# Scores of a hybrid attention step read straight from the split Q and K tiles, two halves in turn

### What does this kernel compute?

```python
# A, one block of 128 queries; q, k: (b, s, head, c = 2 halves, 32)
sc = jnp.einsum("bqhcd,bkhcd->bhcqk", qblk, k).astype(jnp.float32) * scale
sc = jnp.where(kpos[None, :] <= qpos[:, None], sc, -jnp.inf)
p = jax.nn.softmax(sc, axis=-1)
pd = p[:, :, 0] - lam * p[:, :, 1]
out = jnp.einsum("bhqk,bkhd->bqhd", pd.astype(v.dtype), v)
# C: softmax over the keys of three (window, dilation) patterns, merged
...
y = jnp.concatenate([a, b, c], axis=-1) @ w_out
return x + rms_norm(y, ln_post)
```

### What was edited?

Scores read the split tiles directly. There are two sets of QH, QL, KH, KL, for even and odd pairs. The second set and `v_a` lie where the stacks were. All stores to DRAM and stack loads are gone with their semaphores. A product takes the 32 rows (A) or 64 rows (C) of its head and half out of the tiles; per chunk of 512 keys there are three, QH x KH, QH x KL, QL x KH (the fourth part product, QL x KL, is no longer made). In A both halves' banks are waited for first, and then each of the three products is made for half 0 and half 1 in turn. POOL's splits wait for the scores of the pair two before (pair 1 for the end of the projection). The masks are loaded in stage 1, in the last two tiles; `v_a` is issued right after the projection, ahead of the wait for the gate stores.

```diff
-        stack = [[at(f"stack{s}{i}", [P, S], F32R) for i in range(4)] for s in range(2)]
+        QH, QL = [None, at("QH1", [P, S], F32R)], [None, at("QL1", [P, S], F32R)]
+        KH, KL = [None, at("KH1", [P, S], F32R)], [None, at("KL1", [P, S], F32R)]
+        v_a = at("v_a", [P, NQ, W_BR])
...
-        KH, KL = at("KH", [P, S], F32R), at("KL", [P, S], F32R)
+        KH[0], KL[0] = at("KH0", [P, S], F32R), at("KL0", [P, S], F32R)
...
+        def pair_scored(p):
+
+            u = UNITS.index((2 * p + 1, NQ - 1))
+            return ITEM_NO["s", u, 1 if p < 2 else 0] + 1
...
-                if step - 10 in SPLIT_AT and SPLIT_AT.index(step - 10) % 2:
-                    store_pair(0, SPLIT_AT.index(step - 10) // 2)
+                if step == (NT - 2) * KT + 2:
+                    sp.wait_ge(wl_done, NT - 2)
+                    sp.dma_start(mask_a[:], a["c_mask_a"]).then_inc(mask_in, 16)
+                if step == (NT - 1) * KT + 2:
+                    sp.wait_ge(wl_done, NT - 1)
+                    sp.dma_start(mask_c[:], a["c_mask_c"]).then_inc(late_in, 16)
...
-            load_stack(0, 0, FIRST, first_stack)
-            sp.dma_start(mask_a[:], a["c_mask_a"]).then_inc(mask_in, 16)
-            load_stack(0, FIRST, S)
+            for j in range(2):
+                sp.wait_ge(nat_out_done[j], 16 * 4)
+            sp.dma_start(v_a[:], nat_out["va"]).then_inc(va_in, 16)
             gates_stored(sp)
-            sp.dma_start(v_a[:], nat_out["va"]).then_inc(va_in, 16)
-            load_stack(1)
-            sp.dma_start(mask_c[:], a["c_mask_c"]).then_inc(late_in, 16)
             for u in range(NU + 1):
                 h, q = UNITS[u] if u < NU else (8, 0)
-                if q == NQ - 1 and h in (0, 2, 4):
-                    store_pair(h // 2 + 1, 0)
-                    store_pair(h // 2 + 1, 1)
-                if q == 1 and h >= 1 and h + 1 < 8:
-                    load_stack(h + 1)
...
-                if p >= 1 and i == 0:
-                    pool.wait_ge(qk_out, stored(p - 1))
+                if p == 1 and i == 0:
+                    pool.wait_ge(proj, ALL_CHUNKS)
+                if p >= 2 and i == 0:
+                    pool.wait_ge(scored, pair_scored(p - 2))
...
                 high, low = ((QH, QL), (KH, KL))[i // 2]
+                high, low = high[p % 2], low[p % 2]
...
-                    act.wait_ge(qk_out, stored(3))
+                if k >= 6:
+                    act.wait_ge(scored, pair_scored(2))
...
-                sl = stack[h % 2]
-                if u == 0:
-                    pe.wait_ge(first_stack, 16 * 4)
-                if u == FIRST // P or (q == 0 and h >= 1):
-                    pe.wait_ge(stack_in[h % 2], stacked(h))
-                for c in range(2 if h < HA else 1):
-                    it = ("s", u, c)
+                qh, ql, kh, kl = (t[h // 2 % 2] for t in (QH, QL, KH, KL))
+                cq = slice(q * P, (q + 1) * P)
+                if q == 0:
+                    pe.wait_ge(split_done, 4 * (h // 2 + 1))
+                its = [("s", u, c) for c in range(2 if h < HA else 1)]
+                for it in its:
                     keep_free(pe, it)
-                    out = score_bank(it)
-                    for k0 in range(0, w, 512):
...
+                width = DKA if h < HA else DHC
+                for k0 in range(0, w, 512):
+                    ck_ = slice(k0, min(w, k0 + 512))
+                    for a_, b_ in ((qh, kh), (qh, kl), (ql, kh)):
+                        for it in its:
+                            r0 = width * (len(its) * (h % 2) + it[2])
+                            ins = pe.matmul(score_bank(it)[:, ck_], a_[r0:r0 + width, cq], b_[r0:r0 + width, ck_],
+                                            start=(a_ is qh and b_ is kh), stop=(a_ is ql))
+                            if a_ is ql and ck_.stop == w:
+                                ins.then_inc(scored, 1)
```

More of the change, by code:

```diff
@@ L183, in build @@
         v_base = top[0]
-        v_a = at("v_a", [P, NQ, W_BR])
+        top[0] += 2 * 4 * S
         wo = [at("wo0", [P, 2, D], F32R)]
@@ L233, in build @@
         top[0] = nat_base
[L234 removed]
+        QH[0], QL[0] = at("QH0", [P, S], F32R), at("QL0", [P, S], F32R)
         assert top[0] <= p_end
@@ L341, in build @@
         misc_out = sem("misc_out")
-        qk_out = sem("qk_out")
-        first_stack = sem("first_stack")
-        stack_in = [sem(f"stack_in{i}") for i in range(2)]
         va_in, vc_nat_in = sem("va_in"), sem("vc_nat_in")
@@ L438, in build @@
         EARLY_MIX = 2
-        FIRST = 2 * P
-        def stacked(hh):
-            return 16 * sum(4 if x < HA else 3 for x in range(hh % 2, hh + 1, 2))
-        def stored(p):
-            return 16 * sum(6 if x < 2 else 4 for x in range(p + 1))
+        def pair_scored(p):
+            u = UNITS.index((2 * p + 1, NQ - 1))
+            return ITEM_NO["s", u, 1 if p < 2 else 0] + 1
         def keep_free(eng, it):
```

44 lines of the change are left out of this document (removed).

### What does the profiler show before the change?

One profiled execution on the slowest core, in us unless ns is written; L12 is line 12 of the kernel. 1 busy time (PEld: TensorE's weight loads), 2 busy tenths in 40 slices (PEclk: granted clock), 3 DMA queues, 4 the chain that ended last, 5 costly groups with the idle time before them and its releaser, 6 DMA issues.

```text
span 931.5 us, 11456 instructions
## 1 busy us (share of the span) xinstructions
PE 709.3 (76%) x4192; PEld 573.2 (62%) x4192; DVE 522.5 (56%) x845; ACT 334.9 (36%) x729; POOL 285.7 (31%) x195
## 2 busy tenths in 40 slices
PE   4799899999599886896137841877556259979996
PEld 4699898888488765785024521454444256668885
DVE  5646664665385674635237650696834478655222
ACT  6522322313022311211016721676637366652111
POOL 4034455465164553353004201421131262000000
PEclk9999999999799999798558775889878579979999
DMA  7443668966877877656445424332314261812231
GB/s 241 168 150 105 197 199 270 311 205 191 274 259 250 293 218 229 208 177 250 141 142 169 151 93 148 111 102 67 108 53 151 83 187 41 69 1 94 95 107 70
DMA packets 87277, 148.44 MB, mean 159 GB/s; under 512 B 14131, under 2 KB 57955, under 8 KB 87222
## 3 DMA queue, kind: packets, MB, share of 16 engines
q1 hardware_dynamic: 68790, 80.60, 29.0%
q0 software_dynamic: 18432, 67.12, 21.8%
HBM read 124.47 MB, written 23.26 MB: 159 GB/s over the span
## 4 chain that ended last, share of the span: by engine, by line
PE 46%; DMA 28%; DVE 9%; SPq 5%; POOL 4%; issue 4%; ACT 3%; another core or an unknown queue 0%; DVEq 0%; ACTq 0%; POOLq 0%
PE ps L1809 7%; DMA ka_d<-KL 7%; PE ps L1810 6%; PE ps L1811 6%; DMA kc<-in_w_out 4%; DMA TMP<-gate_d 4%; PE ps L1873 4%; PE ps L1945 3%; PE ps L1946 3%; PE ps L1947 3%; DMA kbuf<-in_cache_a_k,index 3%; DMA stack<-kc_d 3%; PE ps L1784 2%; DMA stack<-ka_d 2%; DMA kc_d<-KL 2%
## 5 line engine op out<-in xcount | busy, mean ns | idle before, releaser
L1809 PE MATMUL ps<-xh,wh 128*128 128x344 f32 x576 | 199.5, 346 | 1.5 <-DVE xl L1220 1.5
L1810 PE MATMUL ps<-xl,wh 128*128 128x344 f32 x576 | 189.4, 329 | 0.0
L1811 PE MATMUL ps<-xh,wl 128*128 128x344 f32 x576 | 189.0, 328 | 0.0
L1277 DVE TENSOR_TENSOR prod<-kbuf,qrep 128x1024 f32<-128x1024 f32 x64 | 86.9, 1357 | 99.9 <-DMA kbuf<-in_cache_a_k,index 99.4
L1809 PEld LDWEIGHTS ps<-xh,wh 128*128 128x128 f32 x576 | 112.8, 196 | 23.5 <-issue 23.1
L766 POOL DMA_INDIRECT kbuf<-in_cache_a_k,index x64 | 73.8, 1153 | 133.3 <-DVE sc L1279 127.0
L1810 PEld LDWEIGHTS ps<-xl,wh 128*128 128x128 f32 x576 | 113.2, 196 | 0.0
L1811 PEld LDWEIGHTS ps<-xh,wl 128*128 128x128 f32 x576 | 112.9, 196 | 0.0
L1837 PE MATMUL ps<-stack,stack 128*128 128x512 f32 (+3 forms) x96 | 36.8, 476 | 88.2 <-DMA stack<-ka_d 64.3
L774 POOL DMA_INDIRECT vbuf<-in_cache_a_v,index x64 | 67.7, 1058 | 117.4 <-PE ps L1784 105.0
L1418 DVE CUSTOM_DVE_ANT_0 T<-ps,mask_a 128x128 f32<-128x128 f32 (+7 forms) x64 | 46.1, 754 | 85.2 <-ACT E L1040 50.0
(11 more groups left out here) (262 smaller groups left out, 1183.8 us busy)
## 6 DMA issues: line engine op xcount, KB each, us to landing
wraw<-in_w_in SPq DMA_DIRECT2D x24, 512.0 KB, 8.4
gate_d<-passing SPq DMA_DIRECT2D x8, 516.0 KB, 4.7
TMP<-gate_d SPq DMA_DIRECT2D x8, 516.0 KB, 6.0
xraw<-in_x_prompt SPq DMA_DIRECT2D x8, 512.0 KB, 5.0
out<-nat SPq DMA_DIRECT2D x8, 512.0 KB, 5.4
stack<-kc_d SPq DMA_DIRECT2D x8, 512.0 KB
kc<-in_w_out SPq DMA_DIRECT2D x8, 512.0 KB, 11.9
x_res<-in_x_prompt SPq DMA_DIRECT2D x8, 512.0 KB, 4.2
```

What stands on the lines that cost most here:

```text
L1277: link(dve.tensor_tensor(prod[:], kbuf[n % 2][:], qrep[b % 2][:].unsqueeze(1).to_broadcast([P, CH, W_BR]), ALU.mult))
L1809: pe.matmul(pr, wh[t % 2][:, k, :], xh[:, k, cols], start=(k == 0), stop=False)
L1810: pe.matmul(pr, wh[t % 2][:, k, :], xl[:, k, cols], start=False, stop=False)
L1811: ins = pe.matmul(pr, wl[t % 2][:, k, :], xh[:, k, cols], start=False, stop=(k == KT - 1))
```

### How fast was the old version?

| | us |
|---|---|
| median of the three runs | 931.1 |
| the profiled execution | 933.41 |
| its span, first to last instruction | 931.5 |
| TensorE (PE) busy, share of span | 709.3, 76% |
| PE weight loads | 573.2 |
| VectorE (DVE) busy | 522.5 |
| ScalarE (ACT) busy | 334.9 |
| GpSimd (POOL) busy | 285.7 |
| mean granted TensorE clock (1.0 is 2.4 GHz) | 0.879 |
| bytes moved by DMA | 148.44 MB |

### Did it help?

Change in run time: -8.7%.

The changed kernel takes 847.7 us (median of 4 runs, 844.6 to 855.4) beside 929.9 for the kernel before on the same chip: a ratio of 0.913, 95% interval 0.907 to 0.920. The prediction was 869 us with a range of 841 to 898. The profiled execution took 848.9 us, its span 847.0.

A forecast was written before the change was run, and what follows sets the result against it. It took late transfers (split tile, store to DRAM, load back) as the bound, with no single engine bounding elsewhere. 933.4 us minus 91 removed plus 29 added is 871, less 2 for the median: 869 us, range 841 to 898.

The forecast's parts named there:

- stage 1 (item 5): Stage 1: fewer K-store bytes, 1 MB returning as masks, shorten the V-load wait and slow running: 3 us gained (0 to 6).
- the added work (item 6): Extra score products on TensorE in stage 2: 29 us added, 19 in A and 10 in C (10 to 58).
- Start of stage 2: Units 0 and 1 scored without loads, v_a landing in 12 us: attend 0 27 us earlier (21 to 30).
- Unit 8, unit 16 and unit 32: Waits for stack loads before these units, and before unit 16's second score, vanish: 5.3, 29.5 and 2.6 us gained.
- v_c: Load of v_c for C's attend, with no stack load beside it: wait shrinks by 8 us (0 to 14).
- a new wait of over 10 us on a queue not named here: Sign, anywhere in the kernel, that would show the prediction wrong: such a wait over 10 us.
- w_out: Late C: w_out loads leave and land earlier, shortening TensorE's waits for ScalarE's copies: 12 us gained (0 to 23).
- the rival of the transfers that come back: v_a still takes 16.3 us, v_c and w_out stay late, stage 1's gain is lost: 896 us, chance 0.15.
- four restarts of 1 us: TensorE restarts at the lower clock after each stall; four long stalls fewer: 4 us gained (0 to 8).
- A heads of 44 to 46 us: Sign expected in stage 2: A heads take 44 to 46 us where the fourth took 40.
- One after the other: Rival: the two halves' products in A do not overlap, adding 24 us for 893 us; chance 0.15.
- The slack takes it: Rival: TensorE's idle time absorbs added work, 10 us instead of 29: 850 us; or w_out gives 23: 858; chance 0.17.

The follow-up runs named there:

- before_spread: Kernel before with all work kept, only the stack-path DMAs cut so that no slowest dimension is 2 or 4: 838.2 us, ratio 0.904.
- ghost_shaped: Changed kernel with the removed stores and loads issued again in their old shapes, DRAM to DRAM, only the end waiting for them: 957.9 us, ratio 1.030.
- ghost_all: Changed kernel plus 48 plain 512 KB DRAM-to-DRAM copies at the removed transfers' places in SyncE's queue, only the end waiting: 856.0 us, ratio 0.920.
- sample28: Changed kernel with the sample's last work six units earlier (SAMPLE_AT 28 instead of 34): 838.7 us, ratio 0.903.
- spread_s28: before_spread with the sample's last work six units earlier (SAMPLE_AT 28), nothing else: 839.4 us, ratio 0.899.
- one_product: Changed kernel with only QH x KH computed, two of the three products of every score left out: 831.0 us, ratio 0.893.
- apart_both: Changed kernel with half 0's products in A made before half 1's, both banks still waited for first: 863.9 us, ratio 0.930.
- apart_own: Changed kernel with half 0's products in A made before half 1's, each half waiting only for its own bank: 849.9 us, ratio 0.914.

### Why was the prediction right, and where it was wrong?

The direction and the mechanism of the largest terms held: score 0 needs no load, units 8, 16 and 32 wait for none. The time came out 21 us below the forecast, near the lower end of the range. The two terms most out of size, stage 1 (item 5) and the added work (item 6), erred the same way, so the sum did not come right by their cancelling; the range was just wide enough. Step by step:

1. *Start of stage 2*, 27 us forecast at attend 0. Attend 0 moved from 482.37 to 441.43, by 40.9; 11.7 of that is stage 1, so 29.2. v_a landed in 5.8 us, not the 12 assumed, and was hidden.
2. *Unit 8, unit 16 and unit 32*: head 1, whose end is unit 16's start, gained 19.3 where 20.7 were forecast. The wait before unit 32 is gone too.
3. *v_c*, 8 us: the whole wait of 16.2 went, since the load took 5.8. But C head 0 as a whole lost 1.2: of the gain, 10 us went into the new wait at unit 34, and C head 2 has 6 us more of the same kind. No step of the prediction named it. It costed POOL's splits by their number and their waits and called them nothing, and never asked what DVE does beside them. Its criterion for being wrong, "a new wait of over 10 us on a queue not named here", was met (10.05), by an engine rather than a queue.
4. *w_out*, 12 us: both copy waits, 9.6 and 13.3, are gone. The loads land in 3.5 us, and ScalarE waits 1.4 us for one of them; the longest wait for a copy that is left, 5.2 us in the table of waits, has no load at its end. C head 1 gained 12.1 where 9.5 stood in the sum. In the rival of the transfers that come back it would have gained nothing; that rival is out.
5. *Stage 1*, 3 us forecast, 11.7 measured (438.7 to 427.0). This is the term most out of size. The prediction weighed bytes (2 MB of stores out, 1 MB of masks in) where the shape decided: the K store of [4, 32, S] held a few engines of the 16 for 36 us, and the sample's loads share them. All kernels of the study without stores of that shape, but one, end stage 1 between 422.3 and 428.9, before_spread (424.3) with the same bytes stored in it; ghost_shaped, with that shape, ends it at 449.5. The one is ghost_all, with plain copies between DRAM and DRAM, at 438.5. So, within the few us by which profiles of the same stage 1 differ, the shape is enough to explain the 11.7, while why ghost_all is late too stays open.
6. *Added work*, 29 us forecast (19 in A, 10 in C). The direct comparison with before_spread gives 16 to 18, the one of sample28 with spread_s28 8. Three parts were too high: a short pair takes 0.11 us, not 0.21, so a head's passes are 6.6 us and not 8.0; the share that lands is 24% in A and 50% in C by one_product, not 70 and 75%, as far as that run can tell; and heads 2 and 3 of A even became 4 us shorter each, at a granted clock of 0.91 instead of 0.81 and 0.88. The prediction counted the clock only as four restarts of 1 us. Its sign "A heads of 44 to 46 us" holds for head 1 alone (35.2, 44.6, 39.9, 35.9). What raised the clock was not taken apart. Too low was the common wait for both banks: 1 us a head was set, and apart_both against apart_own gives 14 us for the four A heads when the halves don't overlap.
7. *The rivals.* "One after the other" is refuted by the spacing of 0.23 us a pair. It had 24 us for it; apart_both, which makes it so, costs 15, and apart_own 1. "The slack takes it" (850 us, added work 10 instead of 29) came nearest to the result, with 8 to 18.

The deeper fault lies in the first part, in what bounds the kernel. It read the earlier trace rows as "transfers are late because there are many". The DMA share of 0.35 with 119 GB/s in the stretch of the longest stall was in the earlier trace rows, in plain sight: a stall of 26 us on DMA during which two thirds of the DMA engines do nothing. That asks for the shape of the transfer before anything is rebuilt.

### What carries over to other kernels?

When the chain shows DMA and the DMA row shows a tenth or two, look at the slowest dimension of both sides of the transfers under way; cutting the DMA into pieces of 32 or more rows may be the whole cure, and here it gave at least as much as the rebuilding did. When products are run side by side on row groups, look at the waits that come with it: a common wait for both banks cost 14 us in the one pair of kernels that differ in it, and the concurrency brought 15. When two kernels differ by less than you can explain, compare the granted clock of their stretches before you count instructions. After a stall is removed, lay the timelines of DVE and POOL over each other where POOL's work has moved to.

### What did the runs show of the hardware?

- A DMA with a slowest dimension of 2 ran at 49 GB/s with a tenth of the DMA engines busy, and those queued behind it waited with it: v_a took 16.3 us in before, 9.3 in before_spread, 5.8 in the change; a store of 128 rows took 18.7 in before and 2.9 in before_spread.
- Products on two groups of 32 rows run fully side by side: two of 512 columns every 0.23 us, two of 128 columns every 0.11, each with its own load of weights. By this the Trainium skill ("TensorE: Matmul & The Clock Gate", Part 3) is right that row groups run concurrently.
- A VectorE operation of 32 columns, 0.18 us alone, takes up to 2.4 us when GpSimd works on a tensor of 1024 columns in SBUF at the same time.
- The same A head with the same products took 48.3 us at a granted clock of 0.68 (apart_both) and 35.7 at 0.95 (apart_own), and the kernel with fewer products had the lower clock there (one_product, 0.79 beside 0.91).
- Of the switch between row groups and the full array the rows show 0.30 us from the start of the last 384-column pair (457.33) to the attend products (457.63), where such pairs follow each other after 0.17: about 0.13, near the 0.1 that was set.
